# Loading 31 rows of depthwise weights by two transfers, of 16 and of 15 rows, instead of one

## What was changed

The transfer of the 31 rows becomes two, of rows 0 to 15 and of rows 16 to 30, issued one after the other by ScalarE. Each adds 16 to the same semaphore, so TensorE waits for twelve transfers instead of eleven. Addresses, data and everything else stay.

```diff
             act.wait_ge(rows_cleared, 1)
-            act.dma_start(prm_b[0:W, :], A["conv_w_dw"][0]).then_inc(prm_landed, 16)
+            for r0, r1 in ((0, 16), (16, W)):
+                act.dma_start(prm_b[r0:r1, :], A["conv_w_dw"][0, r0:r1, :]).then_inc(prm_landed, 16)
             n_steps = 0
...
             def turn_parameters(b):
-                pe.wait_ge(prm_landed, 16 * 11)
+                pe.wait_ge(prm_landed, 16 * 12)
```

## The computation

```python
def conformer_conv(h, w_in, b_in, w_dw, b_dw, ln_g, ln_b, w_out, b_out):
    u = h @ w_in + b_in                       # 1024 -> 2048
    a, gate = jnp.split(u, 2, axis=-1)
    u = a * jax.nn.sigmoid(gate)
    u = lax.conv_general_dilated(             # w_dw: (31, 1024), depthwise, causal
        u, w_dw.reshape(CONV_WIDTH, 1, d).astype(u.dtype),
        window_strides=(1,), padding=[(CONV_WIDTH - 1, 0)],
        dimension_numbers=("NWC", "WIO", "NWC"), feature_group_count=d) + b_dw
    u = jax.nn.silu(layer_norm(u, ln_g, ln_b))
    return u @ w_out + b_out

for i in range(2):
    hn = rms_norm(h, norm_mix[i])
    h = h + (conformer_conv if i == 0 else mla)(hn, ...)
    h = h + mem_cross_attention(rms_norm(h, norm_xa[i]), rms_norm(mem, norm_mem[i]), ...)
    h = h + hierarchical_moe(rms_norm(h, norm_ffn[i]), ...)   # 32 experts, top 2 in one group
return rms_norm(h, final_norm)
```

## The kernel as it stood

| | us |
|---|---|
| median of 3 runs | 993.69 (992.52 to 996.41) |
| the profiled execution, its own time | 991.65 |
| span of its records | 989.9 |
| PE busy | 837.0 (85%) |
| DVE busy | 325.4 (33%) |
| ACT busy | 184.9 (19%) |
| chain that ended last: PE | 51% of the span |
| ... DMA | 30% |
| ... DVE | 14% |

### Profiler output for the unedited kernel

How to read it: one execution, slowest core, us unless ns; L and a number is a source line. 1 busy time by engine, 2 the same in 40 slices (tenths; PEclk the granted TensorE clock), 3 DMA queues, 4 the chain that set the end, 5 groups by cost and what they waited for, 6 DMA issues and landing times.

```text
span 989.9 us, 12992 instructions
## 1 busy us (share of the span) xinstructions
PE 837.0 (85%) x5174; PEld 517.0 (52%) x5174; DVE 325.4 (33%) x801; ACT 184.9 (19%) x445; POOL 36.8 (4%) x69
## 2 busy tenths in 40 slices
PE   4999979999989977687878897999997678686776
PEld 4888545586458533353434455558655335342342
DVE  2999973103131201122212246210323112221023
ACT  3301014202121100111003435420221111100012
POOL 3100000000000000000000005400000000000000
PEclk9999989999999988988889999999997898888998
DMA  8797432405348999999999560043041999999994
GB/s 277 213 344 234 129 119 86 169 1 220 130 147 325 410 421 422 422 421 422 423 416 389 182 213 1 22 170 133 38 154 70 423 421 420 422 422 421 422 421 183
DMA packets 75377, 264.27 MB, mean 267 GB/s; under 512 B 9105, under 2 KB 34707, under 8 KB 50751
## 3 DMA queue, kind: packets, MB, share of 16 engines
q1 hardware_dynamic: 75134, 262.91, 68.3%
q10 hardware_dynamic: 192, 0.68, 0.2%
HBM read 262.53 MB, written 1.05 MB: 266 GB/s over the span
## 4 chain that ended last, share of the span: by engine, by line
PE 51%; DMA 30%; DVE 14%; issue 1%; SPq 1%; POOL 1%; ACT 1%; POOLq 0%; DVEq 0%; ACTq 0%
DMA ring<-in_moe_w_down_dram 15%; PE bank L1604 14%; DMA ring<-in_moe_w_up_dram 14%; DVE scratch L1187 10%; PE bank L1592 7%; PE bank L1785 6%; PE bank L1820 4%; PE bank L1765 2%; PE bank L1829 2%; PE bank L1941 2%; PE bank L1705 1%; PE bank L1914 1%; PE bank L1682 1%; PE bank L1844 1%; PE bank L1962 1%
## 5 line engine op out<-in xcount | busy, mean ns | idle before, releaser
L1785 PE MATMUL bank<-ring,scratch 128*32 128x256 f32 x2048 | 152.7, 424 | 50.1 <-DMA ring<-in_moe_w_up_dram 41.5
L1785 PEld LDWEIGHTS bank<-ring,scratch 128*32 128x32 f32 x2048 | 74.6, 121 | 126.4 <-DMA ring<-in_moe_w_up_dram 56.2
L1820 PE MATMUL bank<-ring,scratch 128*32 128x512 f32 x512 | 72.7, 718 | 46.4 <-DMA ring<-in_moe_w_down_dram 38.4
L1604 PE MATMUL bank<-ring,hT 128*128 128x512 f32 x256 | 110.6, 593 | 0.0
L1187 DVE SCALAR_TENSOR_TENSOR scratch<-scratch,prmT 128x256 f32<-128x256 f32 x232 | 97.3, 501 | 0.0
L814 ACT ACTIVATE scratch<-bank 128x512 f32<-128x512 f32 (+3 forms) x82 | 42.9, 524 | 212.5 <-PE bank L1820 108.7
L1604 PEld LDWEIGHTS bank<-ring,hT 128*128 128x128 f32 x256 | 48.6, 190 | 59.6 <-issue 58.8
L1390 DVE TENSOR_TENSOR scratch<-scratch,bank 128x256 f32<-128x256 f32 x16 | 6.7, 421 | 205.2 <-ACT scratch L970 133.4
L1765 PE MATMUL bank<-scratch,xhat 128*128 128x128 f32 x512 | 62.5, 282 | 4.7 <-DVE scratch L1366 4.7
L1765 PEld LDWEIGHTS bank<-scratch,xhat 128*128 128x128 f32 x512 | 60.6, 196 | 11.1 <-issue 11.1
L1820 PEld LDWEIGHTS bank<-ring,scratch 128*32 128x32 f32 x512 | 19.2, 127 | 88.2 <-issue 76.9
(11 more groups left out here) (215 smaller groups left out, 833.5 us busy)
## 6 DMA issues: line engine op xcount, KB each, us to landing
ring<-in_moe_w_gate_dram SPq DMA_DIRECT2D x64, 1024.0 KB, 17.1
ring<-in_moe_w_up_dram SPq DMA_DIRECT2D x64, 1024.0 KB, 18.9
ring<-in_moe_w_down_dram SPq DMA_DIRECT2D x64, 1024.0 KB, 18.0
ring<-in_xa_wkv_dram SPq DMA_DIRECT2D x16, 1024.0 KB, 12.2
ring<-in_conv_w_in_dram SPq DMA_DIRECT2D x8, 1024.0 KB, 12.1
ring<-in_xa_wq_dram SPq DMA_DIRECT2D x8, 1024.0 KB, 8.7
ring<-in_xa_wo_dram SPq DMA_DIRECT2D x8, 1024.0 KB, 5.3
ring<-in_conv_w_out_dram SPq DMA_DIRECT2D x4, 1024.0 KB, 8.9
```

The costliest lines, as they stand in the source:

```text
L1604: ins = mm(b[:, :], lhsT=src[:, k, t * P:(t + 1) * P], rhs=unit(u0 + k // 4, 4, HALF)[:, k % 4, :], start=(k == 0), stop=(k == KD - 1))
L1785: ins = mm(b[e * SLOTS:(e + 1) * SLOTS, half * FF:(half + 1) * FF], lhsT=xg[:, k, q * QUAD + e, :], rhs=w[e][:, k, :], start=(half == k == ...
L1820: ins = mm(bs[f][e * SLOTS:(e + 1) * SLOTS, :], lhsT=hmidT[:, c, e * SLOTS:(e + 1) * SLOTS], rhs=w[e][:, c, f * HALF:(f + 1) * HALF], star ...
```

## Timing with the edit

New time over old: 0.9962, so close to no change.

| | before | after |
|---|---|---|
| median, 20 runs each, us | 995.28 (992.27 to 1001.74) | 991.18 (987.11 to 996.80) |
| ratio after to before | | 0.9962, 95% interval 0.9947 to 0.9976 |
| the profiled execution, its own time, us | 991.65 | 990.82 |
| its span, us | 989.9 | 989.1 |

The kernel became 3.8 us faster by the ratio (0.0038 * 995.28) and 4.1 us by the medians.

The account below looks back on a forecast made before the run. Bound: TensorE's parameter wait in the first 15 us, then ScalarE's memory rows, then VectorE's taps. 5.2 us less at the sigmoid, 0.2 given back: 993.7 - 5.0 = 988.7 us, 8 times in 10 between 986.2 and 992.2.

Parts of the forecast that it names:

- the odd number of rows: ScalarE's queue: 31 weight rows seem to go row after row through one DMA engine; 16 and 15 would spread.
- the parameter wait: TensorE before the parameter transposes: idle 5.24 us until 14.77; parameters there by about 9.5, chain up to 5.24 us earlier.
- the same engine made the memory rows late: ScalarE's wait for the memory rows: they land near 16.5 instead of 21.70 us, sigmoid at about 21.1, 5.2 us less.
- the gain would be carried through the taps: VectorE's unbroken depthwise taps, 9.97 us for each 26, no transfer in them: carry the gain to the output matmuls.
- the expert loads would come as much earlier: Expert loads waiting for ring slots, behind the taps: start as much earlier as the carried gain.
- the late sigmoid: ScalarE's sigmoid, 4.58 us behind the memory rows: forecast at about 21.1 us, 5.2 us less there.
- the start of the sum: Whole kernel: time before the change taken as 993.7 us, from which 5.0 us were subtracted.
- the parameters were not the last to land: Rival at the parameter wait: weights not last; sigmoid gains 0.4 us or nothing, 993.5 or 994 us; no own chance.
- the memory rows would stay at 21.70: Rival at ScalarE's wait: sigmoid gains only 0.4 us or nothing, 993.5 or 994 us; no own chance.
- The releaser that the profile names: At the parameter wait: trace names the last small SyncE transfer; the forecast blamed ScalarE's queue instead; no size or chance.

## Looking back

### Why the prediction was right

**The cause: 31 rows of 4 KB ran through one DMA engine, and the parameters, the first input weights and the memory rows, which all needed this engine, were late.** Cut into 16 and 15 rows they spread, and the first sigmoid and the taps behind it started 4.35 us earlier. The forecast read it from one line: ScalarE's queue still moved 21 packets between 9 and 15 us, long after its issue at 2.27. The packet counts show it. With 31 rows in one transfer the queue moved 48 packets, with 16 and 15 rows 78, with 29 and 2 rows 50, with 17 and 14 rows 62, with a further 31-row transfer behind the change 110. All five are the rows plus one completion for each engine that takes part, if 31, 29 and 17 rows use one engine and 16, 15, 14 and 2 rows use as many engines as rows. The Trainium skill, page "DMA: Bandwidth & Descriptors", section "Why a DMA increments its semaphore by 16 and not by 1", gives this rule: the number of engines is the largest number up to 16 that divides the slowest dimension of the transfer. By that rule, the traces agree in all five counts. The forecast blamed the odd number of rows, and that is not it: 15 is odd and spreads, while 17, 29 and 31 have no divisor from 2 to 16.

**That the parameter wait would go was right.** TensorE started the parameter transposes at 9.62 us instead of 14.77, without idle time. With 29 and 2 rows they started at 14.74, with 17 and 14 rows at 11.74: it is the number of rows on the one engine that sets it, not the number of transfers. The last packet of ScalarE's queue fell between 13.75 and 14 us in the kernel before, between 10.75 and 11 us with 17 and 14 rows, and before 7.5 us with the change: before and with 17 and 14 rows TensorE started within 1 us of it, and with the change it came before TensorE had ended the transposes in front.

**That the same engine made the memory rows late was right, their size was off.** The forecast put their landing at 16.5 us instead of 21.70; it was 17.77. This term was mis-sized: 3.9 us came back instead of 5.2. ScalarE's own work on them, up to the sigmoid, took 4.16 us (21.93 - 17.77) and not the 4.58 us read off before, because 0.42 us of that had been waiting. So the sigmoid started at 21.93 and not at 21.1, and the start of the taps moved by 4.35 us and not by 5.2.

**One hold was missing from the account: the first unit of the input weights.** It landed at 16.4 us before and at 11.1 us after. Had only the parameters come early, TensorE would have stood waiting for it. With the change kept and one more 31-row transfer that nothing waits for early, the parameters were transposed at 9.85 us, but the first GLU matmul waited until 17.25 us, the memory rows landed at 22.50 us, and the kernel took 997.6 us, ratio 1.0021 (0.9995 to 1.0047) against 0.9962 (0.9947 to 0.9976) for the change. Moving the memory rows ahead of the weights in the kernel before, with its 31-row transfer left in place, did not help either: they were there at 15.05 us and the sigmoid came at 28.72 us, behind TensorE. So neither the parameters alone nor the memory rows alone, come early, started the taps earlier. Not tested is whether other 124 KB, spread over all engines, would have held the weights back as the 31-row transfer did; an estimate from the traced 324 GB/s puts them at 0.4 us.

**That the gain would be carried through the taps was right; at the end the runs agree with it, without showing each step.** The groups of 26 taps took the same time in both kernels. All but the first took 10.0 us, as forecast; the first took 14.2 us in both, which the forecast had overlooked and which costs the difference nothing. The lead was 4.37 us behind the taps and 4.09 us where the first expert stage begins to wait for its weights. That the expert loads would come as much earlier was not seen in full: the first wait for them ended 2.85 us earlier, in one pair of traces, where this wait varies by more than a microsecond from run to run. The runs give 3.8 us by the ratio (2.4 to 5.3 by its interval), 4.1 by the medians, where 5.0 was forecast. Of the missing 0.9 to 1.2 us, 0.8 is the late sigmoid. The median, 991.18 us, lies in the range of 986.2 to 992.2, but 2.5 us above the forecast 988.7, and 1.6 of these come from the start of the sum: 993.7 us was the median of three runs, and that of 20 runs of the same kernel is 995.28. The chances stood at even for more than 0.5%; it was 0.38%.

**The rivals.** That the parameters were not the last to land, or that the memory rows would stay at 21.70, fell with the first trace. The releaser that the profile names, the last small transfer of SyncE, was not the cause by its own 1 KB: it is named at 14.74 us with 29 and 2 rows, at 11.74 us with 17 and 14, and costs no wait with 16 and 15, though it was issued within 0.3 us of the same time in all of them. Whether it too landed late, on the same engine, is not shown.

### What to carry to other kernels

Before a small transfer is called cheap, look at how many packets its queue moves and until when: a number of rows without a divisor from 2 to 16, as 31, 29 and 17 here, can put all of it on one of 16 DMA engines, and large transfers of another queue then complete late too. 124 KB in 31 rows cost 5.15 us at the parameters and 3.9 us at a 1 MB transfer of another queue; cutting the rows at 16 took it away, cutting them at 17 or 29 gave part or none of it. When a wait ends late, ask what else shares the late engine before pricing the one wait, and judge a 0.4% effect by the stage where it arises and by many runs, not by two spans.

### What was not expected of the hardware

- One row more on the other side of the cut is worth 2 us: with 16 and 15 rows the first sigmoid started at 21.93 us, with 17 and 14 at 23.89 us, for the same 124 KB.
- The pace of the rows on their engine depends on what the other queue sends. With the memory rows issued ahead of the weights, the 31-row transfer held TensorE until 16.08 us instead of 14.77. The two queues from 9 to 14 us (q1 is SyncE's; packets, MB, share), in the kernel before and then with the memory rows first:

```profile
q1 hardware_dynamic: 1072, 1.50, 93.4%
q10 hardware_dynamic: 21, 0.08, 4.9%
```

```profile
q1 hardware_dynamic: 1600, 1.66, 101.5%
q10 hardware_dynamic: 14, 0.06, 3.4%
```

  From 5 to 9 us ScalarE's queue had moved 19 packets in both. The rows fell behind later, while SyncE's queue was busier and sent more and smaller packets, about 1.0 KB each instead of 1.4 KB on average. Neither was varied by itself, so the reason stays open.
- The run-to-run spread, 9.7 us for the kernel after, is more than twice the effect, and it goes with the granted clock: the six of its 20 runs at a mean clock of 0.937 or 0.939 took 987.1 to 988.3 us, the three at 0.929 or 0.931 took 992.0 to 996.8 us. The mean clock does not settle a time: of the 35 executions of the kernel before beside the experiments, those at 0.936 took 992.1 to 997.6 us.
